# Skipping empty expert slots in the row gather, and scattering the experts' rows by choice and token

**Profile.** One profiled execution on the slowest core, in us unless ns is written; L12 is line 12 of the kernel. 1 busy time (PEld: TensorE's weight loads), 2 busy tenths in 40 slices (PEclk: granted clock), 3 DMA queues, 4 the chain that ended last, 5 costly groups with the idle time before them and its releaser, 6 DMA issues.

```text
span 621.3 us, 6055 instructions
## 1 busy us (share of the span) xinstructions
PE 489.4 (79%) x2162; PEld 278.9 (45%) x2162; DVE 223.2 (36%) x537; ACT 149.1 (24%) x306; POOL 172.9 (28%) x159
## 2 busy tenths in 40 slices
PE   5999939999999999999447999878878685869100
PEld 4686726665754557887433334333323232323000
DVE  3102641599898650356622112111001011100196
ACT  4322303532346663111311112111001011100111
POOL 2343153368424851143311001000000000000675
PEclk9999969999999999999558999998879798998655
DMA  9844466003032003962958999999999999999542
GB/s 322 272 51 52 76 148 251 1 2 135 1 109 95 2 1 112 421 246 73 403 175 343 359 412 422 419 420 420 420 419 419 418 417 419 418 420 410 194 174 101
DMA packets 43239, 154.88 MB, mean 249 GB/s; under 512 B 9384, under 2 KB 9896, under 8 KB 35016
## 3 DMA queue, kind: packets, MB, share of 16 engines
q1 hardware_dynamic: 37352, 133.42, 57.3%
q0 software_dynamic: 3456, 12.58, 5.3%
q10 hardware_dynamic: 2400, 8.47, 3.4%
HBM read 139.26 MB, written 15.20 MB: 249 GB/s over the span
## 4 chain that ended last, share of the span: by engine, by line
PE 49%; DMA 17%; SPq 10%; another core or an unknown queue 9%; DVE 8%; issue 4%; ACT 2%; POOL 1%; DVEq 0%; POOLq 0%; ACTq 0%
DMA wgu<-in_w_up_dram 12%; PE bank L1418 12%; PE bank L1254 9%; PE bank L1359 7%; SPq L473 6%; PE bank L1441 4%; SPq L476 4%; PE bank L1321 3%; PE bank L1299 3%; PE bank L1227 2%; DVE res L1192 2%; PE bank L1274 2%; PE bank L1312 2%; DMA bias<-bias_rows 1%
## 5 line engine op out<-in xcount | busy, mean ns | idle before, releaser
L1418 PE MATMUL bank<-wgu,xeT 128*64 128x512 f32 x512 | 130.8, 669 | 41.2 <-DMA wgu<-in_w_up_dram 40.4
L1418 PEld LDWEIGHTS bank<-wgu,xeT 128*64 128x64 f32 x512 | 43.5, 154 | 117.6 <-issue 113.7
L672 POOL DMA_INDIRECT xe<-h_rows,lsti x16 | 15.2, 952 | 186.1 <-PE bank L1404 173.8
L1114 DVE TENSOR_TENSOR act_row<-bank,sil 128x256 f32<-128x256 f32 x16 | 6.8, 425 | 160.2 <-ACT sil L836 160.1
L1441 PE MATMUL bank<-wd,actT 128*64 128x512 f32 x256 | 57.9, 593 | 2.2 <-ACT actT L843 1.4
L1254 PE MATMUL bank<-xT_high,ring_low 128*128 128x512 f32 x128 | 34.5, 414 | 10.7 <-POOL ring_low L584 10.7
L836 ACT ACTIVATE sil<-bank 128x256 f32<-128x256 f32 x16 | 6.1, 384 | 152.4 <-PE bank L1418 152.4
L584 POOL TENSOR_TENSOR ring_low<-ring,wt_high 128x1024 fp32r<-128x1024 f32 x12 | 28.5, 2378 | 50.6 <-ACT wt_high L716 50.6
L1441 PEld LDWEIGHTS bank<-wd,actT 128*64 128x64 f32 x256 | 19.9, 137 | 37.3 <-issue 37.3
L1254 PEld LDWEIGHTS bank<-xT_high,ring_low 128*128 128x128 f32 x128 | 24.4, 196 | 20.1 <-POOL ring_low L584 11.1
L647 POOL TENSOR_SCALAR lg<-lg,rinv 128x128 f32<-128x128 f32 (+3 forms) x32 | 19.4, 606 | 36.0 <-DVE rinv L1007 36.0
(11 more groups left out here) (189 smaller groups left out, 743.6 us busy)
## 6 DMA issues: line engine op xcount, KB each, us to landing
wgu<-in_w_gate_dram SPq DMA_DIRECT2D x32, 1024.0 KB, 24.3
wgu<-in_w_up_dram SPq DMA_DIRECT2D x32, 1024.0 KB, 24.5
wd<-in_w_down_dram SPq DMA_DIRECT2D x32, 1024.0 KB, 25.7
ring<-in_w_in_dram SPq DMA_DIRECT2D x5, 2048.0 KB, 14.1
y_rows<-ye ACTq DMA_DIRECT2D x16, 512.0 KB, 8.2
wo<-in_w_out_dram SPq DMA_DIRECT2D x2, 2048.0 KB, 7.9
bias_rows<-brow SPq DMA_DIRECT2D x1, 2560.0 KB
h<-in_x_dram SPq DMA_DIRECT2D x4, 512.0 KB, 6.2
```

The costliest lines, as they stand in the source:

```text
L1418: ins = pe.matmul(bank[2 + i][half_rows(n), :], xeT[i][:, k, half_rows(n)], wgu[slots[n]][:, :, k, :], start=k == 0, stop=k == KD - 1)
```

**Old kernel.**

| what | before |
|---|---|
| median of 3 runs | 623.64 us (622.89 to 642.01) |
| the profiled execution | 623.0 us, its span in the trace 621.3 us |
| busy: PE, DVE, POOL, ACT | 489.4, 223.2, 172.9, 149.1 us |
| mean granted TensorE clock | 0.898 |
| DMA queues: hardware q1, software q0, hardware q10 | 133.42, 12.58, 8.47 MB |
| HBM read, written | 139.26, 15.20 MB |

**Computes.**

```python
def hier_moe(h, w_r1, b_r1, w_r2, b_r2, w_gate, w_up, w_down):
    t = h.reshape(-1, D)
    pg = softmax(t @ w_r1 + b_r1);  pg_top, g = lax.top_k(pg, 1)
    lf_g = ...                       # the 8 router values of the chosen group
    pe, e_local = lax.top_k(softmax(lf_g), 2)
    weights = pg_top * pe / jnp.sum(pe, axis=-1, keepdims=True)
    combine = ...                    # weights at the two chosen experts, 0 elsewhere
    for e in range(32):              # w_gate, w_up: 1024x256, w_down: 256x1024
        a = silu(t @ w_gate[e]) * (t @ w_up[e])
        y = y + combine[:, e:e + 1] * (a @ w_down[e])
    return y
h = layer_norm(alpha * h + hier_moe(h, ...), ln2_g, ln2_b)
```

**Change tried.** The row list now holds token + 512 * choice, and a number out of bounds for an empty slot. The gather has a bounds check, so that empty slots fetch nothing (`xe` is cleared once). The store of `ye` becomes an indirect DMA on POOL's queue, to row 512 * choice + token of a `y_rows` of 1024 rows, empty slots again skipped; `y_rows` is zeroed once by a plain DMA that SP issues ahead of its wait for the attention. The eight gathers at the end become plain reads on SP's queue.

```diff
@@ sync
+            sp.wait_ge(zero_ready, 1)
+            sp.dma_start(y_dram.rearrange("(p a) (b n) -> p (a b) n", p=P, n=D // 4),
+                         zero[:, :].unsqueeze(1).to_broadcast([P, 2 * SEQ * 4 // P, D // 4])).then_inc(y_zeroed, 16)
             sp.wait_ge(attn_sb, NT)
...
             sp.wait_ge(y_ps, 2 * PAIRS)
+            sp.wait_ge(y_stored, 16 * PAIRS)
+            for t in range(NT):
+                for c in range(2):
+                    sp.dma_start(yg[t][c][:, :], y_dram[SEQ * c + P * t:SEQ * c + P * t + P, :]).then_inc(y_gathered[t], 16)
@@ gpsimd
+            pool.wait_ge(out_ps, NT)
+            for i in range(2):
+                pool.memset(xe[i][:, :], 0.0).then_inc(xe_clear, 1)
+            pool.wait_ge(xe_clear, 2)
             pool.wait_ge(list_ready, 1)
             pool.wait_ge(h_stored, 16 * NT)
-            pool.wait_ge(out_ps, NT)
 
             def gather(p):
                 i = p % 2
                 if p >= 2:
                     pool.wait_ge(xeT_ps, 2 * (p - 2) + 2)
                 pool.indirect_dma_start(out=xe[i][:, :], out_offset=None, in_=h_dram,
-                                        in_offset=bass.IndirectOffsetOnAxis(ap=lsti[:, p:p + 1], axis=0),
-                                        ).then_inc(gathered[i], 16)
-
+                                        in_offset=bass.IndirectOffsetOnAxis(ap=row_from[:, p:p + 1], axis=0),
+                                        bounds_check=SEQ - 1, oob_is_err=False).then_inc(gathered[i], 16)
+
+            def store_y(p):
+                pool.wait_ge(y_lo, p + 1)
+                pool.wait_ge(y_hi, p + 1)
+                pool.indirect_dma_start(out=y_dram, out_offset=bass.IndirectOffsetOnAxis(ap=row_to[:, p:p + 1], axis=0),
+                                        in_=ye[:, :], in_offset=None,
+                                        bounds_check=2 * SEQ - 1, oob_is_err=False).then_inc(y_stored, 16)
+
+            gather(0)
+            gather(1)
+            pool.wait_ge(row_to_ready, 1)
+            pool.wait_ge(y_zeroed, 16)
             for p in range(PAIRS):
-                gather(p)
+                if p + 2 < PAIRS:
+                    gather(p + 2)
+                store_y(p)
...
-            pool.wait_ge(slot_ready, 1)
-            pool.wait_ge(y_stored, 16 * PAIRS)
-            pool.wait_ge(y_ps, 2 * PAIRS)
-            for t in range(NT):
-                for c in range(2):
-                    pool.indirect_dma_start(out=yg[t][c][:, :], out_offset=None, in_=y_dram,
-                                            in_offset=bass.IndirectOffsetOnAxis(ap=sloti[:, t, c:c + 1], axis=0),
-                                            ).then_inc(y_gathered[t], 16)
@@ scalar, y_out(p)
                 act.activation(ye[:, 512:], bank[5][:, :], ACT.Copy).then_inc(y_hi, 1)
-                act.wait_ge(y_hi, p + 1)
-                act.wait_ge(y_lo, p + 1)
-                act.dma_start(y_dram[P * p:P * p + P, :], ye[:, :]).then_inc(y_stored, 16)
@@ vector
-            for half_no in range(2):
-                ins = dve.tensor_copy(lsti[half_rows(half_no), :], ...)
-            ins.then_inc(list_ready, 1)
+            link(dve.tensor_scalar(lstf[:, :], bank[2][:, 0:PAIRS], float(UNUSED), None, ALU.add))
+            link(dve.tensor_scalar(lsth[:, :], lstf[:, :], float(SEQ), -float(SEQ), ALU.is_ge, ALU.mult))
+            dve.tensor_tensor(row_from[:, :], lstf[:, :], lsth[:, :], ALU.add).then_inc(list_ready, 1)
+            dve.tensor_copy(row_to[:, :], lstf[:, :]).then_inc(row_to_ready, 1)
```

More of the change, by code:

```diff
@@ L64 @@
 BIG = 1e30
+UNUSED = 4096
 NONCAUSAL = -1e38
@@ L223, in layer_kernel @@
         eidx = small("eidx", [NT, 2])
-        tok = small("tok", [NT])
-        lsti = small("lsti", [PAIRS], U32)
+        tok = small("tok", [NT, 2])
+        lstf = small("lstf", [PAIRS])
+        lsth = small("lsth", [PAIRS])
+        row_from = small("row_from", [PAIRS], U32)
+        row_to = small("row_to", [PAIRS], U32)
+        zero = small("zero", [D // 4])
         rk = small("rk", [NT, 2])
-        fits = small("fits", [NT, 2])
-        wfit = small("wfit", [NT, 2])
         over = small("over", [NT, NE])
@@ L239, in layer_kernel @@
         rank1 = small("rank1", [NT, NE])
-        slotf = small("slotf", [NT, 2])
-        sloti = small("sloti", [NT, 2], U32)
         scr = small("scr", [NE])
@@ L249, in layer_kernel @@
         bank = [ctx.enter_context(nc.psum_tensor(f"bank{i}", [P, 512], F32)) for i in range(8)]
-        y_dram = nc.dram_tensor("y_rows", (NE * CAP, D), F32, kind="Internal").ap()
+        y_dram = nc.dram_tensor("y_rows", (2 * SEQ, D), F32, kind="Internal").ap()
         h_dram = nc.dram_tensor("h_rows", (SEQ, D), F32, kind="Internal").ap()
@@ L338, in layer_kernel @@
         list_ready = sem("list_ready")
+        row_to_ready = sem("row_to_ready")
+        xe_clear = sem("xe_clear")
+        zero_ready = sem("zero_ready")
+        y_zeroed = sem("y_zeroed")
         gathered = [sem(f"gathered{i}") for i in range(2)]
-        slot_ready = sem("slot_ready")
         gu_in_slot = [sem(f"gu_in_slot{j}") for j in range(SLOTS)]
@@ L574, in _ @@
                            allow_small_or_imprecise_dtypes=True))
-            pool.iota(tok[:, :], pattern=[[P, NT]], base=0, channel_multiplier=1,
+            pool.iota(tok[:, :, :], pattern=[[P, NT], [SEQ, 2]], base=-UNUSED, channel_multiplier=1,
                       allow_small_or_imprecise_dtypes=True).then_inc(consts_ready, 1)
+            pool.memset(zero[:, :], 0.0).then_inc(zero_ready, 1)
             def tile_low(i):
@@ L1061, in route @@
                 dve.wait_ge(earlier_ready, t + 1)
-                dve.tensor_scalar(hot_tok[:, t, :, :], hot[:, t, :, :], tok[:, t:t + 1], None, ALU.mult).then_inc(hot_tok_ready, 1)
+                dve.tensor_tensor(hot_tok[:, t, :, :], hot[:, t, :, :], tok[:, t, :].unsqueeze(2).to_broadcast([P, 2, NE]),
+                                  ALU.mult).then_inc(hot_tok_ready, 1)
                 link(dve.tensor_scalar(neg[:, t, 0:1], gm8[:, 0:1], -1.0, None, ALU.mult))
@@ L1105, in _ @@
             dve.wait_ge(list_ps, 1)
-            for half_no in range(2):
-                ins = dve.tensor_copy(lsti[half_rows(half_no), :], bank[2][half_rows(half_no), 0:NE].rearrange("s (p n) -> s n p", n=2)[:, half_no, :])
-            ins.then_inc(list_ready, 1)
+            link(dve.tensor_scalar(lstf[:, :], bank[2][:, 0:PAIRS], float(UNUSED), None, ALU.add))
+            link(dve.tensor_scalar(lsth[:, :], lstf[:, :], float(SEQ), -float(SEQ), ALU.is_ge, ALU.mult))
+            dve.tensor_tensor(row_from[:, :], lstf[:, :], lsth[:, :], ALU.add).then_inc(list_ready, 1)
+            dve.tensor_copy(row_to[:, :], lstf[:, :]).then_inc(row_to_ready, 1)
             def gated(p):
@@ L1135, in _ @@
             dve.tensor_copy(mosti[:, :], m8[:, 0:1]).then_inc(count_ready, 1)
[L1137 to L1140, removed]
             dve.wait_ge(gate_exp, NT)
@@ L1146, in _ @@
             link(dve.tensor_tensor(wt[:, :, 1], wt[:, :, 0], zs[:, :, 1], ALU.mult))
-            link(dve.tensor_tensor(wfit[:, :, :], wt[:, :, :], fits[:, :, :], ALU.mult))
             gated(0)
@@ L1191, in _ @@
                 for c in range(2):
-                    link(dve.scalar_tensor_tensor(out=res[:, t, :], in0=yg[t][c][:, :], scalar=wfit[:, t, c:c + 1],
+                    link(dve.scalar_tensor_tensor(out=res[:, t, :], in0=yg[t][c][:, :], scalar=wt[:, t, c:c + 1],
                                                   in1=res[:, t, :], op0=ALU.mult, op1=ALU.add))
@@ L1374, in lists @@
                         for n in range(2):
-                            ins = pe.matmul(bank[2][half_rows(n), 0:NE], at_rank[:, t, c, :], hot_tok[:, t, c, :], start=(t, c) == (0, 0), stop=(t, c) == (NT - 1, 1))
+                            ins = pe.matmul(bank[2][half_rows(n), 0:PAIRS], at_rank[:, t, c, :], hot_tok[:, t, c, :].rearrange("s (p n) -> s n p", n=2)[:, n, :],
+                                            start=(t, c) == (0, 0), stop=(t, c) == (NT - 1, 1))
                 return ins
```

**After the run.** Run time went up by 19.9%.

| what | before | after |
|---|---|---|
| median | 623.27 us (10 runs) | 748.82 us (10 runs) |
| ratio after / before | | 1.1993 (95% interval 1.1969 to 1.2017) |
| profiled execution, its span | 623.0 us, 621.3 us | 748.35 us, 746.6 us |
| first gate and up starts | 324.54 us | 324.54 us |
| last down ends | 576.35 us | 703.31 us |

The account below looks back on a forecast made before the run. The prediction took each pair's chain through the late gather, 20.5 us against 16.2 us of DMA, to bound the loop; 58 us more there, less 4 at the end, gave 675 us on record, range 642 to 700 us.

Parts of the forecast that it names:

- The saved bytes: Expert loop: skipping half of 2048 gathered and 2048 stored 4 KB rows saves about 8.4 MB, 20 us at 419 GB/s.
- the stall of 8.8 us a pair: Between down and the next rows: the late gather makes rows begin about 9 us after down's end instead of 0.2 us.
- the landing of 7 us: Gather behind the scatter in one queue: takes 7 us from issue to arrival, chosen within the old 5.0 to 8.8 us.
- a pair of 20.5 us: One expert-loop pair with its wait for the gather: about 20.5 us, above the 16.2 us its 6.8 MB need.
- a pair's work at 11.7 us: TensorE's rows, gate and up, and down in one pair without waits: 7.09 + 3.60 + 1.04 us, kept unchanged.
- the plain reads at the end: After the expert loop: plain reads replacing the eight final gathers may save some 4 us.
- The zeroing: Clearing `y_rows` during the attention, whose DMA is mostly idle: should cost nothing.
- The prediction's own sum: Whole kernel: time before, plus 58 us for the longer expert loop, less 4 us at the end.
- The two mis-sized terms: Expert loop, each of 13 pairs: TensorE's wait for the gather, 8.8 us, and its work, 11.7 us.
- the ring: Expert loop's repeating chain down, `ye`, scatter, gather, rows, gate and up, down: 13 pairs from near 351 to 617 us.
- what follows the 13 pairs: End of the expert loop: two pairs without a stall, from 617 us to near 634 us.

**Why the prediction was wrong in size.**

**The main cause.** GpSimd issues in order, and the change puts gather(p+3) behind a scatter that must wait for down(p), while TensorE wants the gathered rows right after down(p). TensorE then waited 13 times for a gather, 152.3 us in all, where it had waited 40.4 us for weights before, and the loop grew by 127.0 us. With the gather alone put back ahead of the store, the kernel took 0.9802 times the time before (0.9764 to 0.9839) instead of 1.1993 times; with the old store and the old gather, and only the gather delayed until `ye` was complete, it took 741.27 us. The prediction had named this mechanism and forecast 675 us, within 642 to 700 us. The direction was right; the size was not, 748.82 us.

**The saved bytes.** The prediction said that half of the rows, about 8.4 MB in the loop, would be skipped, worth 20 us in a loop bound by DMA, and that the loop would stop being bound by DMA. The rows were skipped, and the DMA engines were busy 0.65 of the loop instead of 1.00. The 20 us came only in part: with the gather put back in front, the kernel was about 12 us faster than before, and its loop took 238.0 us (251.8 us before). By mean rate times time it moved 95.2 MB at 400 GB/s, against 103.0 MB at 409 GB/s before: fewer bytes, at the old rate, save 19 us, and the lower mean rate takes 5 us back. The rate fell mainly at the loop's end, to 299 GB/s in the last 12 us; from its 56th to its 216th us it was 416 to 419 GB/s.

**The step that failed first: the stall of 8.8 us a pair, and in it the landing of 7 us.** The prediction took 7 us between the 5.0 and 8.8 us of the old gathers, since scatter and gather together move what one gather moved; with `ye` and the issues that gave a stall of 8.8 us a pair. The gathers took 9.2 us and the stall was 11.7 us (152.3 / 13). That is 2.9 x 13 = 38 us. The landing is 2.2 x 13 = 29 us of it. Most of the other 9 us is a step that the prediction put at nothing, the 0.85 us between the end of filling `ye` and the scatter's issue. For the landing, what the gather itself moves was the wrong measure. With the weight loads held back until the gather had landed, it landed in 4.1 us and the kernel took 679.01 us; with the gather ahead of the scatter but as late, it still took 8.4 us. So most of the landing above 4 us is the weight loads, which gate and up and down release as they end, and which fill the DMA engines at 409 to 418 GB/s when the late gather is issued. The prediction had 16.2 us of DMA work inside a pair of 20.5 us, and did not ask where in the pair the spare 4 us would lie; in the pair read from the trace of the kernel after, all idle time lay in TensorE's work (DMA share 0.37) and none in the wait (1.00). The Trainium skill's page "DMA: Bandwidth & Descriptors", section "Queues, rings and completion order", says that each DMA engine takes turns between the queues that have work for it. The trace agrees in so far as the gather lands in 4.1 us without and 9.2 us with loads beside it; no run here shows the turns themselves.

**The step that was left out: the work of a pair grows too.** The prediction kept a pair's work at 11.7 us, read from a pair without waits at a granted clock of 1.00. After the change a pair took 26.0 us, 11.7 of it stall, so 14.3 us of work: 185.5 us in 13 pairs instead of 152.1 us, 33 us more. In each wait the granted clock fell from 1.00 to 0.50, the lower of its two levels (1.2 of 2.4 GHz); the eight transposes after it took 1.97 us instead of 1.04 us, and gate and up 7.5 to 9.2 us instead of 7.0 us. Down, with the clock back at 1.00, took 3.46 us, 0.03 us more than before. The page "TensorE: Matmul & The Clock Gate" of the Trainium skill, section "What's actually happening", calls the throttled state the default one, which activity releases. The trace agrees: 0.50 is what is granted after TensorE has stood idle.

**The ends.** The prediction gave 4 us to the plain reads at the end. The end became 1.7 us shorter. The zeroing was forecast to cost nothing, and it did: the first gate and up starts at 324.54 us in both traces. The prediction's own sum, 623.64 + 58 - 4, is 678 us; it was put on record as 675. The two mis-sized terms, 38 and 33 us, and 2 us of the end are 73 us, where 71 us lie between 678 and 748.82 us: the ring began some 1 us earlier than was taken (349.85 instead of 351 us), and what follows the 13 pairs was some 1 us shorter (15.7 instead of 17 us).

**What to carry to other kernels.**

An engine that issues DMAs in order is a resource with a queue: moving a store onto it puts every later load behind whatever that store waits for. Before such a move, ask for each load which event now releases it and when its consumer wants it; here one pair of lead hid a landing of 9.8 us, and no lead cost 20% of the kernel. Take a late load's price from its landing among the transfers that the same moment releases, and add what TensorE loses at the lower clock after each wait.

**What the runs showed of the hardware.**

The landing time of a gather depended far more on its neighbours than on its size: 128 slots, half of them skipped, took 4.1 us with the weight loads held back, 9.2 us beside them and 9.8 us in the loop with the DMA engines full. The full gather took 8.8 us in the kernel before, and 10.1 us when it was issued as late as here (all medians). Slots out of bounds moved no bytes: the software queue moved 8.40 MB for 2 x 2048 slots of 4 KB, half of them empty.
